# A residual block on eight cores: the first h blocks in single transfers, x transposed inside waits, and the right output half gathered in one PSUM bank

## The chip, the cores and the metric

The program runs on all 8 cores of one Trainium2 chip (two dies, cores 0 to 3 and 4 to 7). The time is that of the slowest core, in device microseconds (us). In the profile PE is TensorE (matmuls, with PEld for its loads of the stationary operand), DVE is VectorE, ACT is ScalarE, POOL is GpSimd, and SP is SyncE, which here issues the loads.

## The reference

One layer of a streaming encoder, with 1024 rows of 1024 channels, all float32. Shortened:

```
xn   = rmsnorm(x, norm_mix_g)
proj = xn @ w_in                       # 1024 x 2048: h, gate_b, gate_c, v
y    = concat(gate_b * conv3(gate_c * h), pooled_and_mapped(v))
x    = x + y @ w_out                   # 1024 x 1024
xn   = rmsnorm(x, norm_mlp_g)
hid  = square(relu(xn @ w_ff1))        # 1024 x 4096
x    = x + hid @ w_ff2                 # 4096 x 1024
out  = rmsnorm(x, norm_final_g)
```

The convolution and the pooling look back up to 16 rows.

## The kernel before

Each core computes 128 rows of the output and reads all weights (47 MB in all). The 16 rows ahead of its own (the halo) are computed again for h, c and v.

**Exact products from three rounded ones.** Every float32 weight block (128 rows by 512 columns, 256 KB) is split in two fp32r numbers: ACT writes `w_hi` (`split_hi`, L427), DVE writes `w_lo = raw - w_hi` (`split_lo`, L544). The activations are split likewise. TensorE then adds three products: hi by hi, lo by hi, hi by lo (L804). A piece of v, h or c costs two more matmuls a block for the halo rows (L852, L855).

**Order of the work.** The list `PIECES` orders everything: v and h (8 blocks each, in pieces of one or two blocks), c and b (pieces of four), the output projection `out`, then eight chunks of ff1 and ff2. Piece numbers index that list. `TRANSFERS` groups pieces to one DMA each; SP issues them in that order, a load waiting until DVE has split what lay in its place of the ring `raw` (32 blocks). ACT and DVE split piece after piece; between the splits their queues hold the other steps, each written out at a piece number (`if n == ...`). The split blocks lie in a ring of 20 blocks. TensorE takes the pieces in the same order. All waits are semaphores; no scheduler moves anything.

**The start.** Piece 0 comes with the `head` transfer (with the first two column blocks of x transposed), pieces 1, 2 (h's blocks 0 and 1, one transfer of 512 KB), 3 and 4 follow. The other six blocks of x's transpose come in two transfers `x_t_rest` (blocks 2 and 3, then 4 to 7). TensorE transposes all eight blocks back to rows (L935) after piece 4 (`V_HALF`), for the residual and the mean square. The h pieces 7 and 8 share one transfer of 1 MB, piece 9 (the last of h) shares one of 1.5 MB with piece 10 (c's first four blocks).

**The gates.** Piece 14 is the first of `out`. In the middle of it TensorE transposes `b_sb` (L861), which ACT copies from PSUM (L440) once it has split piece 16 and copied `gate_parts` and `zt` and scaled the last tap (L484, L486, L490): in ACT's queue these stand behind `split_hi(16)`.

**The end.** The columns of the output come in a left and a right half of 512 (`wide(0)`, `wide(1)`), the right one in two quarters of 256 (`QUARTERS`). The left half's ff2 sums stay in one bank. The right half's sums of chunks 0 to 5 are read out and added to the residual x by DVE (L610); chunks 6 and 7 go in matmuls of 256 columns to two other banks (`BANK_LAST`, L819), the last piece split by columns. Since the block works on x rather than x normalised, DVE adds `x + inv_mean * sum` (L699 for the left half, L704 for each quarter). Squares are summed by ACT for the left half and the first quarter (L525), by DVE for the second (L711). The root (L529), three small steps (L722, L725, L728) and the last multiplications (L732, L533) follow, then three stores.

Of the kernel before, what the change touches and what calls it, by code (L numbers as in the profile page):

```python
# [8 lines left out]
P = 128  # L9
# [26 lines left out]
Piece = namedtuple("Piece", "kind c n k0 nk quarter", defaults=[None])  # L36
# [13 lines left out]
def pieces():  # L50

    out = [Piece("v", 0, 0, 0, 1), Piece("v", 0, 0, 1, 1), Piece("h", 0, 0, 0, 2), Piece("v", 0, 0, 2, 1), Piece("v", 0, 0, 3, 1)]
# [14 lines left out]
    out += ff2_pieces(CHUNKS - 1)[:-1] + [Piece("ff2", CHUNKS - 1, 1, 2, 1, quarter) for quarter in range(2)]  # L67
# [21 lines left out]
LONG_TRANSFERS = range(64, 96)  # L89
# [53 lines left out]
BANK_LAST = (0, 2)  # L143
# [32 lines left out]
def build(nc):  # L176
# [12 lines left out]
    with ExitStack() as ctx:  # L189
# [28 lines left out]
        assert nc.sbuf_base % 256 == 0  # L218
        zt = sb("zt", [P, JB, LOOK_BACK + T])
# [42 lines left out]
        quarter_done, all_but_last_added = sem("quarter_done"), sem("all_but_last_added")  # L262
        last_squared = sem("last_squared")
# [37 lines left out]
        y_hi, y_lo = left_hi, left_lo  # L301

# [33 lines left out]
        def _(sp):  # L336
# [11 lines left out]
            load(2)  # L348

# [5 lines left out]
            load(3)  # L355
            load(4)
            load_x_t_rest(1)
            for t in range(V_HALF + 1, TRANSFER_OF[H_END + 1] + 1):
                load(t)
# [57 lines left out]
        def _(act):  # L417
# [29 lines left out]
            split_hi(2)  # L447
            activations_hi(0, REST_PARTS[0])
            split_hi(3)
            split_hi(4)  # L450
            activations_hi(0, REST_PARTS[1])
            split_hi(5)
            split_hi(V_END)

            for n in range(V_END + 1, len(PIECES)):
# [66 lines left out]
            for i, at in enumerate((wide(0), QUARTERS[0])):  # L522
                act.wait_ge(added, i + 1)
                act.wait_ge(squared, 3 + i)
                nc.scalar.activation(squares[:, at], x[:, at], ACT.Square,  # L525
                                     accum_out=sumsq[:, 4 + i:5 + i]).then_inc(squared, 1)
            act.wait_ge(part_mean_ready, 2)
            act.wait_ge(last_squared, 1)
            nc.scalar.activation(root[:, 2:3], sumsq[:, 6:7], ACT.Sqrt, scale=0.25 / D,  # L529
                                 bias=part_mean[:, 2:3]).then_inc(root_ready, 1)  # L530
# [8 lines left out]
        def _(dve):  # L539
# [57 lines left out]
            split_lo(2)  # L597
            activations_lo(0, REST_PARTS[0])
            split_lo(3)
            split_lo(4)  # L600
            activations_lo(0, REST_PARTS[1])
            split_lo(5)
            split_lo(V_END)

            for n in range(V_END + 1, len(PIECES)):
                split_lo(n)
                if n == FF2_END[CHUNKS - 3][1] + 2:
                    dve.wait_ge(inv_mean_ready, 2)
                    dve.wait_ge(piece_done, FF2_END[CHUNKS - 3][1] + 1)
                    nc.vector.scalar_tensor_tensor(x[:, wide(1)], psum[BANK_FF2[1]][:, :], inv_mean[:, 2:3],  # L610
                                                   x[:, wide(1)], ALU.mult, ALU.add).then_inc(all_but_last_added, 1)
# [72 lines left out]
                if n == FF1_END[4] + 2:  # L684
# [5 lines left out]
                    nc.vector.reciprocal(inv_mean[:, 2:3], meansq[:, 2:3]).then_inc(inv_mean_ready, 1)  # L690
# [348 lines left out]
```

## Time and profile before

| | us |
|---|---|
| timed runs (three) | 160.1, 160.31, 160.63; median 160.31 |
| the profiled execution's own time | 160.48 |
| its span on the slowest core (core 5) | 158.6 |
| spans of the eight cores | 157.4 to 158.6 |
| loads over the span | 300 GB/s, 47.09 MB |

The span runs from the first to the last instruction; the time also holds what lies around it, 1.9 us here. Times in the rows are from the span's start. Busy shares are means over stages with different limits, so each stage is read by what its waits end on.

### The profile page before, as it was taken

What the parts mean: (1) busy time and instruction counts of PE and PEld (TensorE: products, weight loads), DVE (VectorE), ACT (ScalarE), POOL (GpSimd) and SP (SyncE); (2) the same over time, 40 slices, a digit from 0 to 9 for tenths busy, and PEclk for the clock granted to TensorE, in tenths of its full rate; (3) what the DMA queues carried; (4) which work ended last, traced back from release to release, by engine and by line L of the source; (5) the groups of instructions that cost most, each with busy time, mean ns of one, the idle gap of its engine ahead of it and who ended that gap; (6) DMA issues with size and microseconds to landing.
All of it is one profiled execution on the core that took longest, in us unless ns stands there. A gap on an engine that the chain in (4) does not pass through costs nothing.

```text
span 158.6 us, 2607 instructions; the slowest of 8 cores (157.4 to 158.6 us)
## 1 busy us (share of the span) xinstructions
PE 148.9 (94%) x710; PEld 122.1 (77%) x710; DVE 127.8 (81%) x154; ACT 116.7 (74%) x151; POOL 11.8 (7%) x26
## 2 busy tenths in 40 slices
PE   6989989999999999999999999999999999999930
PEld 6758856888878888788888888888888888889820
DVE  0657476978888989999996996999896689999852
ACT  3377258699798929598789959797786899797331
POOL 4384006000000000000000000000000000000020
PEclk9999999999999999999999999999999999999997
DMA  5899999999999999999999999999999999992003
GB/s 145 222 301 333 328 319 352 345 347 329 353 333 341 351 355 331 351 351 331 335 312 353 333 331 314 327 353 314 351 335 331 353 354 329 333 343 101 0 0 132
DMA packets 8077, 47.77 MB, mean 301 GB/s; under 512 B 896, under 2 KB 1280, under 8 KB 3968
## 3 DMA queue, kind: packets, MB, share of 16 engines
q1 hardware_dynamic: 7920, 47.35, 89.0%
q10 hardware_dynamic: 144, 0.26, 0.4%
q8 instruction: 6, 0.10, 0.3%
q14 instruction: 7, 0.06, 0.1%
HBM read 47.09 MB, written 0.52 MB: 300 GB/s over the span
## 4 chain that ended last, share of the span: by engine, by line
PE 80%; DMA 9%; DVE 3%; SPq 3%; ACT 2%; issue 1%; DVEq 0%; ACTq 0%
PE bank L804 67%; DMA raw<-weights 9%; PE bank L819 3%; PE bank L861 3%; SPq L344 2%; PE bank L852 2%; PE bank L855 2%; ACT w_hi L427 1%; DVE x_rows L615 1%; DVE w_lo L544 1%; SPq L352 1%; PE bank L888 1%; PE bank L897 1%; PE bank L886 1%; PE bank L917 1%
## 5 line engine op out<-in xcount | busy, mean ns | idle before, releaser
L544 DVE TENSOR_TENSOR w_lo<-raw,w_hi 128x1024 fp32r<-128x1024 f32 (+2 forms) x79 | 103.1, 1344 | 17.2 <-ACT w_hi L427 16.4
L427 ACT ACTIVATE w_hi<-raw 128x1024 fp32r<-128x1024 f32 (+2 forms) x79 | 87.3, 1149 | 15.2 <-DMA raw<-weights 12.8
L804 PE MATMUL bank<-w_hi,xt_hi 128*128 128x512 f32 x104 | 32.9, 406 | 0.9 <-ACT w_hi L427 0.9
L804 PE MATMUL bank<-w_lo,xt_hi 128*128 128x512 f32 x104 | 31.9, 396 | 0.7 <-DVE w_lo L544 0.6
L804 PE MATMUL bank<-w_hi,xt_lo 128*128 128x512 f32 x104 | 31.3, 391 | 0.0
L804 PEld LDWEIGHTS bank<-w_lo,xt_hi 128*128 128x128 f32 x104 | 19.1, 188 | 6.8 <-issue 3.0
L804 PEld LDWEIGHTS bank<-w_hi,xt_lo 128*128 128x128 f32 x104 | 19.5, 188 | 4.3
L804 PEld LDWEIGHTS bank<-w_hi,xt_hi 128*128 128x128 f32 x104 | 18.6, 190 | 5.0 <-issue 1.9
L804 PE MATMUL bank<-w_lo,left_hi 128*128 128x512 f32 x64 | 19.4, 391 | 0.0
L804 PE MATMUL bank<-w_hi,left_hi 128*128 128x512 f32 x64 | 19.3, 392 | 0.0
L804 PE MATMUL bank<-w_hi,left_lo 128*128 128x512 f32 x64 | 19.2, 392 | 0.0
L804 PEld LDWEIGHTS bank<-w_hi,left_lo 128*128 128x128 f32 x64 | 11.9, 188 | 2.5
L804 PEld LDWEIGHTS bank<-w_lo,left_hi 128*128 128x128 f32 x64 | 11.9, 188 | 2.5
L804 PEld LDWEIGHTS bank<-w_hi,left_hi 128*128 128x128 f32 x64 | 11.9, 188 | 2.4
L413 POOL TENSOR_TENSOR mixer<-x_rows,mixer 128x512 f32<-128x512 f32 x1 | 1.3, 1292 | 122.5 <-DVE x_rows L699 122.5
L509 ACT ACTIVATE mixer<-bank 128x512 f32<-128x512 f32 x8 | 4.7, 593 | 5.0 <-PE bank L804 4.9
L852 PE MATMUL bank<-w_hi,halo_t 128*128 128x512 f32 x24 | 7.5, 394 | 0.0
L855 PE MATMUL bank<-w_lo,halo_t 128*128 128x512 f32 x24 | 7.4, 390 | 0.0
L867 PE MATMUL bank<-ones 128*128 128x128 f32 x20 | 4.6, 428 | 1.5 <-DVE ones L589 1.5
L512 ACT ACTIVATE hid<-mixer 128x512 f32<-128x512 f32 x8 | 5.1, 632 | 0.6
L867 PEld LDWEIGHTS bank<-ones 128*128 128x128 f32 x20 | 4.3, 331 | 1.4 <-issue 1.4
L852 PEld LDWEIGHTS bank<-w_hi,halo_t 128*128 128x128 f32 x24 | 4.5, 188 | 1.1
(105 smaller groups left out, 106.0 us busy)
## 6 DMA issues: line engine op xcount, KB each, us to landing
raw<-weights SPq DMA_DIRECT2D x27, 1024.0 KB, 19.6
raw<-weights SPq DMA_DIRECT2D x4, 2048.0 KB, 15.4
raw<-weights SPq DMA_DIRECT2D x12, 512.0 KB, 20.1
raw<-weights SPq DMA_DIRECT2D x1, 1536.0 KB, 17.4
raw<-weights SPq DMA_DIRECT2D x5, 256.0 KB, 7.6
raw<-head SPq DMA_DIRECT2D x1, 480.0 KB, 3.7
pool_map_head_sb<-pool_map_head SPq DMA_DIRECT2D x1, 320.0 KB, 17.6
raw<-x_t_rest SPq DMA_DIRECT2D x1, 256.0 KB, 8.4
```

Source lines behind the costliest of these rows:

```text
L344: sp.dma_start(raw[:, in_raw(group.start, group.stop)], source(group)).then_inc(raw_landed[t % LANDINGS], 16)
L352: sp.dma_start(front_and_raw[:, at], x_t_rest_in[:, at]).then_inc(x_t_rest_landed[i], 16)
L427: nc.scalar.activation(w_hi[:, in_split(n)], raw[:, in_raw(n, n + 1)], ACT.Copy).then_inc(w_hi_ready, 1)
L509: nc.scalar.activation(relu[c % 2], psum[BANK_FF1[c % 2]][:, :], ACT.Relu).then_inc(relu_ready, 1)
L512: nc.scalar.activation(hid[:, c % 2, :], relu[c % 2], ACT.Square).then_inc(hid_ready, 1)
L544: nc.vector.tensor_tensor(w_lo[:, in_split(n)], raw[:, in_raw(n, n + 1)], w_hi[:, in_split(n)].bitcast(F32), ALU.subtract).then_inc(w_lo_r ...
L804: done = nc.tensor.matmul(target(p), stationary, moving, start=first and i == 0, stop=last and i == 3 * p.nk - 1)
L819: done = nc.tensor.matmul(psum[BANK_LAST[q]][:, 0:QUARTER], block_of(p, kk)[activations == "lo"], (w_lo if weights == "lo" else w_hi)[:, a ...
L852: nc.tensor.matmul(psum[BANK_HALO[p.kind]][:, :], halo_t[:, p.k0 + kk, :], w_hi[:, split_block(n, kk)], start=first and kk == 0, stop=False)
L855: done = nc.tensor.matmul(psum[BANK_HALO[p.kind]][:, :], halo_t[:, p.k0 + kk, :], w_lo[:, split_block(n, kk)], start=False, stop=last and ...
L861: last = nc.tensor.transpose(psum[bank][:, j * T:(j + 1) * T], src[:, j * P:(j + 1) * P], ident[:, :])
L867: nc.tensor.matmul(psum[BANK_WARM][:, 0:P], ones[:, :], ones[:, :], start=True, stop=True)
```

## The change

Four things change.

1. h's first two blocks become two pieces of one block, with one transfer each. The later h pieces keep two blocks each but have a transfer of their own, and c's first piece too. All pieces from 2 on have a number higher by one in the new kernel; `TRANSFERS` has 51 entries in place of 50.
2. The eight transposes of x (L923 now) are spread: two before piece 2, two inside piece 3, four before piece 6.
3. `LONG_TRANSFERS` reaches from block 96 to block 112: the blocks 96 to 111 come in two transfers of eight blocks (2 MB) in place of four of four.
4. The right half of the output stays in one bank from chunk 0 to the end, in matmuls of 512 columns. Its residual is added by TensorE: ACT and DVE write the two fp32r parts of `x * meansq` (in `halo_t`, no longer needed), and `add_residual` multiplies each with the identity in fp32r. The bank then holds the new x times `meansq`. ACT squares it straight from PSUM with `inv_mean` as its scale, the last multiplications read PSUM, and `gain` of that half is scaled by `inv_mean` beforehand. DVE's L610, both L704, L711 and one small addition go.

```diff
-    out = [Piece("v", 0, 0, 0, 1), Piece("v", 0, 0, 1, 1), Piece("h", 0, 0, 0, 2), Piece("v", 0, 0, 2, 1), Piece("v", 0, 0, 3, 1)]
+    out = [Piece("v", 0, 0, 0, 1), Piece("v", 0, 0, 1, 1), Piece("h", 0, 0, 0, 1), Piece("h", 0, 0, 1, 1), Piece("v", 0, 0, 2, 1), Piece("v", 0, 0, 3, 1)]
...
-    out += ff2_pieces(CHUNKS - 1)[:-1] + [Piece("ff2", CHUNKS - 1, 1, 2, 1, quarter) for quarter in range(2)]
+    out += ff2_pieces(CHUNKS - 1)[:-1] + [Piece("ff2", CHUNKS - 1, 1, k0, 1) for k0 in (2, 3)]
...
-LONG_TRANSFERS = range(64, 96)
+LONG_TRANSFERS = range(64, 112)
...
-    out = [range(n, n + 1) for n in range(V_END + 1)]
-    out += [range(V_END + 1, V_END + 3), range(V_END + 3, H_END + 2)]
-    first = H_END + 2
+    out = [range(n, n + 1) for n in range(B_END + 1)]
+    first = B_END + 1
...
                         nc.scalar.activation(squares[:, wide(half)], x[:, wide(half)], ACT.Square,
                                              accum_out=sumsq[:, 2 + half:3 + half]).then_inc(squared, 1)
+                    nc.scalar.activation(one[:, :], ident[:, :], ACT.Copy).then_inc(one_ready, 1)
+                if n == FF1_END[4] + 4:
+                    act.wait_ge(mean_step, 2)
+                    nc.scalar.activation(residual_hi, x[:, wide(1)], ACT.Copy, scale=meansq[:, 2:3]).then_inc(residual_hi_ready, 1)
...
+            act.wait_ge(half_done, 1)
+            act.wait_ge(inv_mean_ready, 2)
+            nc.scalar.activation(squares[:, wide(1)], psum[BANK_FF2[1]][:, :], ACT.Square, scale=inv_mean[:, 2:3],
+                                 accum_out=sumsq[:, 5:6]).then_inc(squared, 1)
+            act.wait_ge(squared, 5)
+            act.wait_ge(part_mean_ready, 1)
+            nc.scalar.activation(root[:, 2:3], sumsq[:, 5:6], ACT.Sqrt, scale=0.25 / D,
+                                 bias=part_mean[:, 1:2]).then_inc(root_ready, 1)
...
-                if n == FF2_END[CHUNKS - 3][1] + 2:
-                    dve.wait_ge(inv_mean_ready, 2)
-                    dve.wait_ge(piece_done, FF2_END[CHUNKS - 3][1] + 1)
-                    nc.vector.scalar_tensor_tensor(x[:, wide(1)], psum[BANK_FF2[1]][:, :], inv_mean[:, 2:3],
-                                                   x[:, wide(1)], ALU.mult, ALU.add).then_inc(all_but_last_added, 1)
...
+                    nc.vector.tensor_scalar_mul(gain[:, wide(1)], gain[:, wide(1)], inv_mean[:, 2:3]).then_inc(gain_scaled, 1)
+                if n == FF1_END[4] + 4:
+                    dve.wait_ge(residual_hi_ready, 1)
+                    nc.vector.scalar_tensor_tensor(residual_lo, x[:, wide(1)], meansq[:, 2:3], residual_hi.bitcast(F32),
+                                                   ALU.mult, ALU.subtract).then_inc(residual_ready, 1)
...
-            for i, at in enumerate(QUARTERS):
-                dve.wait_ge(quarter_done, i + 1)
-                nc.vector.scalar_tensor_tensor(x[:, at], psum[BANK_LAST[i]][:, 0:QUARTER], inv_mean[:, 2:3],
-                                               x[:, at], ALU.mult, ALU.add).then_inc(added, 1)
-
...
-            nc.vector.scalar_tensor_tensor(squares[:, QUARTERS[1]], x[:, QUARTERS[1]], 1.0, x[:, QUARTERS[1]], ALU.mult, ALU.mult,
-                                           accum_out=sumsq[:, 6:7]).then_inc(last_squared, 1)
...
-                nc.vector.scalar_tensor_tensor(result[:, at], x[:, at], final_rstd[:, :], gain[:, at],
+            for i, at in enumerate(QUARTERS):
+                nc.vector.scalar_tensor_tensor(result[:, at], psum[BANK_FF2[1]][:, i * QUARTER:(i + 1) * QUARTER],
+                                               final_rstd[:, :], gain[:, at],
                                                ALU.mult, ALU.mult).then_inc(scaled, 1)
...
+            def add_residual():
+
+                pe.wait_ge(one_ready, 1)
+                pe.wait_ge(residual_ready, 1)
+                for part in (residual_hi, residual_lo):
+                    nc.tensor.matmul(psum[BANK_FF2[1]][:, :], one[:, :], part, start=False, stop=False)
...
-                    for landed in x_t_rest_landed:
-                        pe.wait_ge(landed, 16)
-                    for k in range(KB):
...
+            pe.wait_ge(ident_ready, 1)
+            transpose_x(range(PAIR))
             for n in range(2, len(PIECES)):
                 p = PIECES[n]
                 if n == V_HALF + 1:
+                    transpose_x_rest(1)
...
+                if n == 3:
+                    products(n, lambda: transpose_x_rest(0), 2)
+                    halo_products(n).then_inc(piece_done, 1)
...
+                if n == FF1_END[5]:
+                    add_residual()
```

What moves is shown at two places of TensorE's queue and at one of ACT's. First TensorE's start, from the halo products of pieces 0 and 1 to the first v piece of two blocks, in the kernel before (`raw` with `ident` is a transpose of x; `halo_t` a halo product):

```order
L804 MATMUL bank<-w_hi,xt_hi 128x512 x2
L804 MATMUL bank<-w_hi,xt_lo 128x512 x2
L804 MATMUL bank<-w_lo,xt_hi 128x512 x2
L852 MATMUL bank<-w_hi,halo_t 128x512 x2
L855 MATMUL bank<-w_lo,halo_t 128x512 x2
...
L935 MATMUL bank<-ident,raw 128x128 x8
L804 MATMUL bank<-w_hi,xt_hi 128x512 x2
```

The same place in the new kernel:

```order
L923 MATMUL bank<-ident,raw 128x128 x2
L804 MATMUL bank<-w_hi,xt_hi 128x512
...
L804 MATMUL bank<-w_hi,xt_lo 128x512
L923 MATMUL bank<-ident,raw 128x128 x2
L804 MATMUL bank<-w_lo,xt_hi 128x512
...
L923 MATMUL bank<-ident,raw 128x128 x4
L804 MATMUL bank<-w_hi,xt_hi 128x512 x2
```

The first h work starts with one block rather than two, and the transposes stand at three places rather than one; their number is the same.

Second, the last matmuls of TensorE, from the last piece of the left half on, before:

```order
L804 MATMUL bank<-w_lo,xt_hi 128x512 x2
L819 MATMUL bank<-w_hi,xt_hi 128x256 x4
L819 MATMUL bank<-w_hi,xt_lo 128x256 x4
L819 MATMUL bank<-w_hi,xt_hi 128x256 x2
L819 MATMUL bank<-w_hi,xt_lo 128x256 x2
L819 MATMUL bank<-w_lo,xt_hi 128x256 x4
L819 MATMUL bank<-w_hi,xt_hi 128x256 x2
L819 MATMUL bank<-w_hi,xt_lo 128x256 x2
L819 MATMUL bank<-w_lo,xt_hi 128x256 x4
```

and in the new kernel:

```order
L804 MATMUL bank<-w_lo,xt_hi 128x512 x2
L824 MATMUL bank<-w_hi,xt_hi 128x512 x2
L824 MATMUL bank<-w_hi,xt_lo 128x512 x2
L824 MATMUL bank<-w_hi,xt_hi 128x512
L824 MATMUL bank<-w_hi,xt_lo 128x512
L824 MATMUL bank<-w_lo,xt_hi 128x512 x2
L824 MATMUL bank<-w_hi,xt_hi 128x512
L824 MATMUL bank<-w_hi,xt_lo 128x512
L824 MATMUL bank<-w_lo,xt_hi 128x512 x2
```

24 matmuls of 256 columns became 12 of 512; the same happened to the two right pieces of chunk 6.

Third, the end of ACT's queue, before and then after:

```order
L525 ACTIVATE mixer,sumsq<-x_rows 128x512 [waits added,squared]
L525 ACTIVATE mixer,sumsq<-x_rows 128x256 [waits added,squared]
L529 ACTIVATE root<-sumsq,part_mean 128x1 [waits part_mean_ready,last_squared]
L533 ACTIVATE mixer<-mixer,final_rstd 128x512 [waits gained,final_rstd_ready]
L535 DMA out<-mixer 128x512 [waits scaled_first]
```

```order
L531 ACTIVATE mixer,sumsq<-x_rows 128x512 [waits added,squared]
L534 ACTIVATE mixer,sumsq<-bank,inv_mean 128x512 [waits half_done,inv_mean_ready]
L538 ACTIVATE root<-sumsq,part_mean 128x1 [waits squared,part_mean_ready]
L542 ACTIVATE mixer<-mixer,final_rstd 128x512 [waits gained,final_rstd_ready]
L544 DMA out<-mixer 128x512 [waits scaled_first]
```

The second square is now 512 columns from PSUM and waits for TensorE (`half_done`); before it was 256 columns and waited for DVE, as did the root.

## Rows read from the trace of the kernel before

**Rows 1.** The page: each engine's busy time in us (share of the span) and instructions.

```profile
PE 148.9 (94%) x710; PEld 122.1 (77%) x710; DVE 127.8 (81%) x154; ACT 116.7 (74%) x151; POOL 11.8 (7%) x26
```

**Rows 2.** Spans and granted clocks of two cores.

```profile
core 4: 157.8 us, clock 0.995
core 5: 158.6 us, clock 0.994
```

**Rows 3.** The chain that ended last, in order of time: start, us, what.

```profile
77.93 10.94 PE bank L804 x48
...
143.47 2.87 PE bank L819 x24
```

**Rows 4.** The timeline of the start, core 5: start, us, instruction, [idle before <-releaser].

```profile
8.60 1.06 ACT L427 ACTIVATE w_hi<-raw 128x1024 fp32r<-128x1024 f32 x1 [1.60 <-DMA raw<-weights]
...
9.80 0.70 PE L804 MATMUL bank<-w_hi,xt_hi 128*128 128x512 f32 x2 [0.58 <-ACT w_hi L427]
...
14.87 1.04 PE L935 MATMUL bank<-ident,raw 128*128 128x128 f32 x8
15.05 1.23 DVE L544 TENSOR_TENSOR w_lo<-raw,w_hi 128x1024 fp32r<-128x1024 f32 x1 [0.85 <-ACT w_hi L427]
...
16.67 0.62 PE L804 MATMUL bank<-w_lo,xt_hi 128*128 128x512 f32 x2
...
19.61 2.01 ACT L427 ACTIVATE w_hi<-raw 128x1024 fp32r<-128x1024 f32 x2 [3.13 <-DMA raw<-weights]
...
20.82 0.70 PE L804 MATMUL bank<-w_hi,xt_hi 128*128 128x512 f32 x2 [0.34 <-ACT w_hi L427]
...
24.98 0.70 PE L804 MATMUL bank<-w_lo,xt_hi 128*128 128x512 f32 x2 [0.31 <-DVE w_lo L544]
...
29.10 1.07 PE L804 MATMUL bank<-w_hi,xt_hi 128*128 128x512 f32 x4
```

**Rows 5.** Windows, core 5: busy us by engine, clock, DMA share, GB/s.

```profile
5.00:10.00 5.00, 4.42 (x17) 2.77 (x16) 2.69 (x7) 2.67 (x6) 2.60 (x10) 1.00 0.95 261
10.00:15.00 5.00, 4.84 (x22) 3.64 (x22) 4.19 (x9) 3.74 (x8) 3.53 (x6) 1.00 1.04 336
```

**Rows 6.** The timeline of ACT around piece 16, core 4.

```profile
44.20 1.92 ACT L427 ACTIVATE w_hi<-raw 128x2048 fp32r<-128x2048 f32 x1 [0.32 <-DMA raw<-weights]
...
47.96 0.67 ACT L440 ACTIVATE mixer<-bank,rstd 128x512 f32<-128x512 f32 x1
```

**Rows 7.** The timeline of PE inside piece 14, core 4.

```profile
48.81 0.60 PE L861 MATMUL bank<-ident,mixer 128*128 128x128 f32 x4
```

**Rows 8.** The same place, core 5.

```profile
49.68 0.60 PE L861 MATMUL bank<-ident,mixer 128*128 128x128 f32 x4
```

**Rows 9.** The timeline from 94 us on, core 5; the last three are of piece 52.

```profile
94.88 0.60 ACT L509 ACTIVATE mixer<-bank 128x512 f32<-128x512 f32 x1 [1.96 <-PE bank L804]
...
110.39 2.01 ACT L427 ACTIVATE w_hi<-raw 128x1024 fp32r<-128x1024 f32 x2 [0.73 <-DMA raw<-weights]
...
111.63 1.23 DVE L544 TENSOR_TENSOR w_lo<-raw,w_hi 128x1024 fp32r<-128x1024 f32 x1 [0.26 <-PE bank L804]
...
114.62 0.62 PE L804 MATMUL bank<-w_hi,xt_hi 128*128 128x512 f32 x2
```

**Rows 10.** The timeline of the end, core 5.

```profile
145.66 2.10 ACT L427 ACTIVATE w_hi<-raw 128x1024 fp32r<-128x1024 f32 x3 [0.82 <-DMA raw<-weights]
...
150.33 0.64 ACT L525 ACTIVATE mixer<-x_rows 128x512 f32<-128x512 f32 x1 [2.57 <-DVE x_rows L699]
...
150.87 0.19 ACT L525 ACTIVATION_READ_ACCUMULATOR mixer<-x_rows 128x1 f32 x1
...
151.32 0.64 PE L819 MATMUL bank<-w_lo,xt_hi 128*128 128x256 f32 x4
151.83 0.88 DVE L704 SCALAR_TENSOR_TENSOR x_rows<-bank,inv_mean,x_rows 128x256 f32<-128x256 f32 x2 [1.65 <-PE bank L819]
...
153.48 0.29 ACT L529 ACTIVATE root<-sumsq,part_mean 128x1 f32<-128x1 f32 x1 [0.50 <-DVE part_mean L715]
```

More of the change, by code:

```diff
@@ L301, in build @@
         y_hi, y_lo = left_hi, left_lo
+        residual_hi, residual_lo = (halo_t[:, blocks_of(i).start:blocks_of(i).stop, :].rearrange("p k t -> p (k t)") for i in range(NH))
         def hidden(c, lo):
@@ L348, in _ @@
             load(2)
+            load(3)
             def load_x_t_rest(i):
@@ L354, in _ @@
             load_x_t_rest(0)
-            load(3)
             load(4)
+            load(V_HALF)
             load_x_t_rest(1)
-            for t in range(V_HALF + 1, TRANSFER_OF[H_END + 1] + 1):
+            for t in range(TRANSFER_OF[V_HALF] + 1, TRANSFER_OF[H_END + 1] + 1):
                 load(t)
@@ L520, in _ @@
                                              ACT.Copy).then_inc(hid_hi_ready, 1)
[L522 to L530, printed above, removed]
+            act.wait_ge(added, 1)
+            act.wait_ge(squared, 3)
+            nc.scalar.activation(squares[:, wide(0)], x[:, wide(0)], ACT.Square, accum_out=sumsq[:, 4:5]).then_inc(squared, 1)
+            act.wait_ge(half_done, 1)
[6 more added lines that the diff above has]
+                                 bias=part_mean[:, 1:2]).then_inc(root_ready, 1)
             act.wait_ge(gained, 1)
@@ L806, in products, with last_pass @@
                 return done
-            def quarter_pass(n, q, step):
+            def add_residual():
[3 more added lines that the diff above has]
+                    nc.tensor.matmul(psum[BANK_FF2[1]][:, :], one[:, :], part, start=False, stop=False)
+            def last_pass(n, step):
                 p = PIECES[n]
-                blocks = 2 if p.quarter is not None else p.nk
                 if step == "hi lo":
@@ L816, in quarter_pass @@
                 activations, weights = step.split()
-                for kk in range(blocks):
-                    at = split_block(n, 0, kk * QUARTER, QUARTER) if p.quarter is not None else split_block(n, kk, q * QUARTER, QUARTER)
-                    done = nc.tensor.matmul(psum[BANK_LAST[q]][:, 0:QUARTER], block_of(p, kk)[activations == "lo"],
-                                            (w_lo if weights == "lo" else w_hi)[:, at],
-                                            start=p.c == CHUNKS - 2 and p.k0 == 0 and kk == 0 and step == "hi hi",
-                                            stop=p.quarter == q and kk == blocks - 1 and step == "hi lo")
-                return done
-            def quarters_of(n):
-                for step in ("hi hi", "lo hi", "hi lo"):
-                    for q in range(len(QUARTERS)):
-                        done = quarter_pass(n, q, step)
+                for kk in range(p.nk):
+                    done = nc.tensor.matmul(target(p), block_of(p, kk)[activations == "lo"],
+                                            (w_lo if weights == "lo" else w_hi)[:, split_block(n, kk)], start=False,
+                                            stop=n == len(PIECES) - 1 and step == "hi lo")
                 return done
@@ L925, in transpose_hidden, with transpose_x, transpose_x_rest @@
                 transpose_blocks(BANK_HID[c % 2], hid[:, c % 2, :], hid_transposed)
+            def transpose_x(blocks):
+                for k in blocks:
+                    done = nc.tensor.transpose(psum[BANK_ROWS[k // JB]][:, k % JB * P:(k % JB + 1) * P], x_t(k), ident[:, :])
+                    if k % JB == JB - 1:
+                        done.then_inc(rows_transposed, 1)
+            def transpose_x_rest(i):
+                pe.wait_ge(x_t_rest_landed[i], 16)
+                transpose_x(REST_PARTS[i])
+            pe.wait_ge(ident_ready, 1)
+            transpose_x(range(PAIR))
             for n in range(2, len(PIECES)):
@@ L1012, in streamed @@
             w, at = {"out": (wout, p.n * WIDE), "ff1": (ff1, p.c * WIDE), "ff2": (ff2, p.n * WIDE)}[p.kind]
-        if p.quarter is not None:
-            rows, at = slice((p.c * JB + p.k0) * P, (p.c * JB + p.k0 + 2) * P), at + p.quarter * QUARTER
-            return rows_by_partition(w[rows, at:at + QUARTER])
         return rows_by_partition(w[rows, at:at + WIDE])
```

59 lines of the change are left out of this document (23 added, 36 removed).

## The prediction

> **What bounds the kernel now.** I read the page first, then the cores, the chain that ended last, the timelines of start and end, and last the place where the cores differ. The page says TensorE: 148.9 of 158.6 us [rows 1]. The chain agrees for the long middle: one stretch of it is 48 matmuls of 512 columns in 10.94 us, with nothing else in it [rows 3], so 0.228 us each is the pace, and what is not waiting there can't be shortened by earlier weights alone. ACT and DVE run ahead of it: piece 52 has its high half begun at 110.39, its low half at 111.63, and TensorE comes to it at 114.62 [rows 9].
>
> Time is therefore to be had in three places only: where TensorE waits near the start, in what it multiplies, and after its last matmul.
>
> The start waits for loads. TensorE begins h's first piece at 9.80 after ACT's split, which waited 1.60 us for a load of two blocks; later ACT waits 3.13 us for the 1 MB transfer, so TensorE reaches h's next piece at 20.82 after a wait, and the low half of piece 8 at 24.98, after a DVE that is late [rows 4]. c begins at 29.10 on core 5.
>
> The cores aren't alike. Core 5 is slowest by 0.8 us over core 4 [rows 2]. And core 4 is held by something else: ACT waits there for the transfer of piece 16 until 44.20, and its queue then runs without a break to the copy of b, done at 47.96 + 0.67 = 48.63 [rows 6], which TensorE transposes from 48.81 [rows 7]. On core 5 the same transposes begin at 49.68 [rows 8]. So core 4 is there on the heels of the loads, core 5 is 0.87 us behind.
>
> **The change, part by part.** The sum is made against the profiled execution, 160.48; the median of the timed runs is 160.31, 0.17 less.
>
> *Start, TensorE's side.* The number of matmuls and transposes is the same. h's first block is a load of its own, so TensorE starts it right behind the halo products rather than at 9.80, and the transposes (1.04 us in one lump at 14.87) fill time that was waited. What stops the advance is the first v piece of two blocks: its low half is ready at 15.05 + 1.23 = 16.28, and its low product began at 16.67 [rows 4]. In the new kernel that product can begin at about 16.35, no earlier, as the bytes ahead of it are the same. From there to c there are 46 matmuls (6 of this piece, 10 in each of four), 46 x 0.228 = 10.5, and I allow 0.35 for the halo's small matmul and its wait: c could begin at 27.2, against 29.10, if h's loads no longer end late. They should not: 1 MB in one transfer held up the blocks that were there first; as two of 512 KB the first needs, at the 336 GB/s of 10 to 15 us [rows 5], 1.6 us, and lands near 17, where it is wanted at 20. Core 5 would gain 1.9.
>
> *Start, the loads' side.* The advance lasts only as far as the loads allow. Core 4's transposes of b stay at 48.81, since the transfer of piece 16 has the same bytes ahead of it as before. With core 5 free, core 4 is the slowest: from 49.68 to 48.81, so **-0.87**. Bounds: 0, if the load comes later by that much; -1.9, if the run's landings are better than core 4's here. I take -0.87, the only case whose both ends have rows.
>
> *DMA issues.* SP issues one load more in the start; each is far ahead of its landing, and nothing is moved past another queue. 256 KB loads are slower, though: 261 GB/s in 5 to 10 us, where they prevail, against 336 in 10 to 15 [rows 5]. Two of them in place of one of 512 KB: 0.52 MB x (1/261 - 1/336) = 0.45 us later for all behind, at most. I put the likeliest at 0, for the earlier window also has the queue's filling in it, and keep 0.45 for the range.
>
> The Trainium skill (DMA: Bandwidth & Descriptors, section Bandwidth) speaks against this part: transfers should be batched to 1 MiB or more to get three quarters of the peak, and it lists 64 KB at 138 and 1 MB at 341 GB/s. By that rule all of the finer loads would cost, not only the two smallest. The trace bears it out in part: 336 GB/s in a window made of 256 and 512 KB loads is no less than the skill's 1 MB figure, 261 in the window ahead of it is [rows 5]. It is a rival below.
>
> *Longer transfers in the middle.* The first half of each 2 MB transfer is signalled when the second has landed, 1.05 MB / 336 GB/s = 3.1 us later at most. ACT has 1.96 us idle there, waiting for TensorE's ff1 [rows 9], and TensorE is 114.62 - 110.39 - 1.05 = 3.2 us behind the high half [rows 9]. Together 5.1 covers 3.1: **0**. With that cover gone it would be up to 1.1 us for each of the two transfers.
>
> *Additions of ACT and DVE.* ACT gains a copy of the identity and a scaled copy of 512 columns (0.67, as the one with a scale of [rows 6]); DVE a scaling of 512 columns (at most the 0.88 of its two halves of 256 in [rows 10]) and the low part of the residual (0.88 by the same row). They lie at pieces 47 to 50, about 2 us in all on the busier DVE, inside the 3.2 us lead; queued behind them on both engines are the splits, and what is late next would be the splits of pieces 50 and 51, and ACT's next wait for a load (0.73 us, [rows 9]) takes back the rest. **0**; bound +0.5, if the lead is used up there. DVE loses as much at the end.
>
> *TensorE's products.* 24 narrow matmuls take 2.87 us, 0.1196 each [rows 3], and there are 48. 24 wide ones take 24 x 0.228 = 5.47 against 5.74: -0.27. The two residual products, no trace of them, but of the same shape and type as the others: 2 x 0.228 = +0.46. **+0.19**. Bounds: 0 (if TensorE were waiting then for loads), and +0.6 if fp32r with the identity ran at half pace.
>
> *The end.* TensorE's last matmul ends at 151.32 + 0.64 = 151.96; the root starts at 153.48, 1.52 later [rows 10]. Between lie the additions of both quarters, and two squares. New: ACT's square can start 0.11 after the matmul (the delay of L704 behind the first quarter), takes 0.67 with its scale [rows 6], 0.09 more for the accumulator (0.73 from 150.33 to 151.06 with a 0.64 square, [rows 10]), and 0.10 to the root: 0.97. **-0.55**. From the root on, everything is as before; the last multiplications read PSUM, as L704 did in the same 0.88 for two [rows 10]. Bounds: -0.3 to -0.7, if PSUM reads there differ by a quarter.
>
> Sum: -0.87 + 0.19 - 0.55 = -1.23. 160.48 - 1.23 = 159.25, and with the 0.17 off for the runs 159.1 us, 0.8% faster.
>
> **The rivals.**
>
> *Finer loads slow the stream.* TensorE's gain is capped by loads, so any delay of them counts in full. With the 0.45 from above the start brings 0.42: 159.5. If all 2.1 MB of h, which now come in 256 and 512 KB loads, ran at 261 rather than 336 GB/s, all behind would be 1.8 us late: core 4's gates at 50.6, 0.9 behind where core 5's were. 160.31 + 0.93 - 0.36 = 160.9, slower. It decides from a delay of 1.23 on; beyond 1.7 it is measurably slower. For it: the low rate of the first 10 us. Against: the DMA share is 1.04 at 10 to 15 us, with 256 and 512 KB loads in it [rows 5].
>
> *The start's gain doesn't show.* Core 5 was slowest in this execution by 0.8 over core 4 [rows 2]; if timed runs are mostly set by cores like core 4, only end and products count: 160.31 - 0.36 = 159.95, not to be told from no change.
>
> *The whole start's gain shows.* If the landing of piece 16 was late on core 4 by chance: -1.9 rather than -0.87 gives 158.1. But the last loads then press: ACT waits for one until 145.66 [rows 10], three splits take 2.1, and so TensorE could end no more than some 3 us earlier; loads between may be nearer, so I think of 158.4.
>
> *A new wait in the middle*, at pieces 38 to 52, from longer transfers or the added steps: +0.5 to +1, thus 159.6 to 160.1.
>
> **How the numbers follow.** The measurement tells about 0.3% (0.48 us) from no change, so faster is below 159.83, slower above 160.79. My forecast (158.7 to 159.5) 0.42; whole start's gain 0.14; finer loads at their small price or a small new wait, still under 159.83, 0.18; end alone, or a wait that eats the start, 0.16; loads truly slower, or several stalls, 0.10. That makes faster 0.74, same 0.16, slower 0.10. The range takes in the bounds of start and middle: 158.3 to 160.1; the forecast's own is 158.7 to 159.5.
>
> **What the new profile would show.** Right: c begins near 27.2 on all cores; no wait before the second h pieces; TensorE waits for ACT's copy of b inside piece 15, after a wait of ACT for the load of piece 17; the root starts about 1.0 us after the last matmul; the residual products stand in a row at 0.23 us. Wrong: a new wait of TensorE for a split around 94 to 118 us; the loads' windows of the first 30 us below 320 GB/s; the b transposes of the slowest core still at 49.5 or later. I would be wrong in sign if the weights' stream lost more than 1.2 us by smaller loads.

## The result, and the profile after

The changed kernel is slower: 161.92 us median against 160.35 for the kernel before, timed side by side (17 runs each), ratio 1.0078 with a 95% interval of 1.0059 to 1.0097. The forecast was 159.1. Runs in which cores of one die had a lower granted clock (here one, at 174.62), and two other outliers (162.65 in start only, 162.4 in late issue), are left out of every ratio in this document, though not of the medians. The profiled execution took 161.05, with a span of 159.1.

The page after, the line that answers to [rows 1]:

```profile
PE 149.5 (94%) x688; PEld 120.2 (76%) x688; DVE 127.7 (80%) x151; ACT 118.4 (74%) x154; POOL 10.2 (6%) x26
```

The two cores of [rows 2], after:

```profile
core 4: 158.0 us, clock 0.991
core 5: 159.1 us, clock 0.988
```

Nothing in these lines shows a loss of more than 1 us; it is a matter of where the engines stand. The start first, in the timeline of core 5, against [rows 4]:

```profile
9.77 0.47 PE L804 MATMUL bank<-w_hi,xt_hi 128*128 128x512 f32 x1
...
14.89 1.23 DVE L553 TENSOR_TENSOR w_lo<-raw,w_hi 128x1024 fp32r<-128x1024 f32 x1 [0.77 <-ACT w_hi L429]
...
16.26 0.70 PE L804 MATMUL bank<-w_lo,xt_hi 128*128 128x512 f32 x2
...
19.97 0.62 PE L804 MATMUL bank<-w_hi,xt_hi 128*128 128x512 f32 x2
...
27.20 1.07 PE L804 MATMUL bank<-w_hi,xt_hi 128*128 128x512 f32 x4
```

The waits of 0.58, 0.34 and 0.31 us are gone, and c begins at 27.20 instead of 29.10. The transposes of b, against [rows 8]:

```profile
48.00 0.63 PE L855 MATMUL bank<-ident,mixer 128*128 128x128 f32 x4
```

They begin 1.68 us earlier. That is core 5, which was the latest of the eight in the profile before. Over the eight cores the mean start of c went from 28.26 to 27.31, and that of the transposes of b from 48.87 to 48.17: the gain of a typical core is 0.95 and then 0.70 us, about half of core 5's. It is lost from 91 us on, in the stretch of [rows 9]; the timeline of core 5 after:

```profile
91.93 1.06 ACT L429 ACTIVATE w_hi<-raw 128x1024 fp32r<-128x1024 f32 x1 [2.65 <-DMA raw<-weights]
...
92.89 0.58 ACT L526 ACTIVATE left_hi<-bank 128x512 fp32r<-128x512 f32 x1
93.16 1.23 DVE L553 TENSOR_TENSOR w_lo<-raw,w_hi 128x1024 fp32r<-128x1024 f32 x1 [1.93 <-PE bank L804]
...
93.62 0.70 PE L804 MATMUL bank<-w_hi,left_hi 128*128 128x512 f32 x2 [0.53 <-ACT left_hi L526]
...
103.74 1.24 DVE L688 STREAM_TRANSPOSE mixer<-raw 128x1024 f32<-128x1024 f32 x1
...
108.32 0.72 ACT L512 ACTIVATE halo_t<-x_rows,meansq 128x512 fp32r<-128x512 f32 x1 [0.56 <-DVE meansq L596]
...
108.60 0.49 DVE L698 TENSOR_SCALAR mixer<-mixer,inv_mean 128x512 f32<-128x512 f32 x1
...
109.00 2.35 DVE L553 TENSOR_TENSOR w_lo<-raw,w_hi 128x1024 fp32r<-128x1024 f32 x2
...
110.16 2.94 ACT L429 ACTIVATE w_hi<-raw 128x1024 fp32r<-128x1024 f32 x3
...
110.37 0.70 PE L804 MATMUL bank<-w_lo,left_hi 128*128 128x512 f32 x2 [0.31 <-DVE w_lo L553]
...
118.19 0.61 PE L813 MATMUL bank<-halo_t,one 128*128 128x512 f32 x2
```

Two things are to be seen. ACT waits 2.65 us for the first 2 MB transfer, and behind that split in its queue stands the conversion of the hidden activations (L526), which TensorE needs for the same piece: it waits 0.53 for it. Then DVE, which has lost its lead, gets its transposes of `gain`, the mean, the new scaling of `gain` and the new residual part between the splits. ACT's new step waits 0.56 for DVE's mean; two older steps stand behind it, and the split of the next piece begins at 110.16. TensorE waits 0.31 for DVE's low split. The residual products are the last row: two, 0.46 us to the start of the next matmul (118.65).

The end, against [rows 10]:

```profile
152.49 0.61 PE L824 MATMUL bank<-w_lo,xt_hi 128*128 128x512 f32 x2
153.26 0.69 ACT L534 ACTIVATE mixer<-bank,inv_mean 128x512 f32<-128x512 f32 x1 [1.14 <-PE bank L824]
153.84 0.19 ACT L534 ACTIVATION_READ_ACCUMULATOR mixer<-bank,inv_mean 128x1 f32 x1
...
154.18 0.29 ACT L538 ACTIVATE root<-sumsq,part_mean 128x1 f32<-128x1 f32 x1
```

The root starts 1.08 us after the last matmul (153.10), before 1.52. What it gives is smaller than what the middle takes.

### The profile page after: what moved, and what is told of

Read it like the earlier page. It is cut to its first block, busy times and chain, and to the rows that moved or that the text cites. A ratio compares the mean times of both kernels' runs of the same rounds, so it can differ in the third digit from the quotient of the medians.

```text
span 159.1 us, 2556 instructions; the slowest of 8 cores (158.0 to 159.1 us)
## 1 busy us (share of the span) xinstructions
PE 149.5 (94%) x688; PEld 120.2 (76%) x688; DVE 127.7 (80%) x151; ACT 118.4 (74%) x154; POOL 10.2 (6%) x26
## 4 chain that ended last, share of the span: by engine, by line
PE 51%; DMA 26%; DVE 8%; issue 6%; ACT 6%; DVEq 1%; ACTq 0%; SPq 0%
PE bank L804 38%; DMA raw<-weights 23%; DVE w_lo L553 6%; PE bank L846 3%; PE bank L849 3%; ACT w_hi L429 3%; DMA raw<-head 3%; PE bank L855 2%; PE bank L824 2%; PE bank L882 1%; PE bank L891 1%; ACT mixer L507 1%; PE bank L880 1%; ACT left_hi L482 1%; PE bank L923 1%
## 5 line engine op out<-in xcount | busy, mean ns | idle before, releaser
L804 PE MATMUL bank<-w_hi,xt_hi 128*128 128x512 f32 x108 | 33.9, 402 | 0.6 <-DVE xt_hi L601 0.4
L804 PE MATMUL bank<-w_lo,xt_hi 128*128 128x512 f32 x108 | 33.2, 394 | 0.3 <-DVE w_lo L553 0.2
L804 PE MATMUL bank<-w_hi,xt_lo 128*128 128x512 f32 x108 | 32.7, 391 | 0.0
L804 PEld LDWEIGHTS bank<-w_lo,xt_hi 128*128 128x128 f32 x108 | 20.0, 188 | 5.8 <-issue 1.8
L804 PEld LDWEIGHTS bank<-w_hi,xt_lo 128*128 128x128 f32 x108 | 20.3, 188 | 4.4
L804 PEld LDWEIGHTS bank<-w_hi,xt_hi 128*128 128x128 f32 x108 | 19.5, 188 | 4.4 <-issue 1.0
L526 ACT ACTIVATE left_hi<-bank 128x512 fp32r<-128x512 f32 x6 | 3.5, 581 | 2.7 <-PE bank L855 2.7
L706 DVE TENSOR_TENSOR left_lo<-bank,left_hi 128x512 fp32r<-128x512 f32 x6 | 4.1, 686 | 1.6 <-ACT left_hi L526 1.6
```

Source lines behind the costliest of these rows:

```text
L526: nc.scalar.activation(hidden(c, False), by_block(psum[BANK_HID[c % 2]][:, :]), ACT.Copy).then_inc(hid_hi_ready, 1)
L706: nc.vector.tensor_tensor(hidden(c, True), by_block(psum[BANK_HID[c % 2]][:, :]), hidden(c, False).bitcast(F32), ALU.subtract).then_inc(hi ...
L804: done = nc.tensor.matmul(target(p), stationary, moving, start=first and i == 0, stop=last and i == 3 * p.nk - 1)
```

## The experiments

Eleven kernels, and the changed one again, are read in two ways. The first is the time, that of the slowest core; it moves by some tenths of a us between groups, so each stands beside the kernel before in its own group (160.71, 160.80, 160.28). The expectations name their theories by letters and say what each means where it first stands; their times in us were reckoned from a kernel before at 160.35 to 160.8, so what counts is the difference to it. The second is a table from the profiles: at which time, as a mean over the eight cores, TensorE began the piece that starts with a given block of the stream of weights (block numbers are the same in all kernels, piece numbers are not), as a difference to the kernel before:

```
block                24     60     96    104    112    120    128    152    168
before            40.27  68.23  93.80  99.60 105.17 110.97 116.52 133.91 145.44
after             -0.94  -0.70  -0.52  -0.09  -0.08  +0.99  +1.44  +1.53  +1.38
after, again      -0.64  -0.51  -0.44  +0.06  +0.07  +1.21  +1.67  +1.76  +1.61
start only        -0.80  -0.56  -0.55  -0.55  -0.55  -0.39  -0.39  -0.02  +0.12
long only         +0.01  +0.01  +0.05  +0.20  +0.24  +0.79  +0.80  +0.71  +0.71
bank only         -0.14  -0.14  -0.15  -0.15  -0.14  +0.29  +0.74  +0.71  +0.79
no long           -0.80  -0.50  -0.48  -0.47  -0.34  +0.60  +1.06  +1.17  +1.02
start, less       -0.66  -0.45  -0.45  -0.45  -0.45  -0.45  -0.45  -0.53  -0.54
before, less      +0.00  +0.03  +0.03  +0.03  +0.04  +0.03  +0.04  -0.05  -0.06
moved             -0.71  -0.40  -0.39  -0.39  -0.29  -0.00  +0.00  +0.18  +0.52
bank moved        -0.02  -0.02  -0.02  -0.02  -0.01  +0.00  -0.00  +0.04  +0.37
gain early        -0.25  -0.25  -0.25  -0.25  -0.25  -0.25  -0.26  -0.34  -0.01
start, gain early -0.28  -0.04  -0.03  -0.03  -0.04  +0.06  +0.06  +0.11  +0.45
late issue        -0.22  -0.20  -0.19  -0.19  -0.19  -0.20  -0.19  -0.28  -0.28
```

Kernels with the old start differ by up to 0.26 at block 24, those with the changed start by up to 0.30 (0.66 with start, gain early, where the clock of two cores fell), which is the scatter of one profile; what tells is how a line changes from column to column.

**The change in parts.** Four kernels, one group (kernel before: 160.71).

*Start only*: the kernel before with these lines and the queue orders that follow from them:

```diff
+    out = [..., Piece("h", 0, 0, 0, 1), Piece("h", 0, 0, 1, 1), ...]
...
+    out = [range(n, n + 1) for n in range(B_END + 1)]
...
+            transpose_x(range(PAIR))
```

> The kernel before with the start of the change alone (h's first blocks apart, finer transfers, spread transposes). Theory A, the loss is made in the middle by DVE's added steps and by the two longer transfers: the start's gain shows, c begins at about 27.2, and the time falls by 0.5 to 0.9 us, to 159.5 to 159.9. Theory B, the small transfers slow the whole stream, which shows in timed runs though not in the one profile: no gain or a loss, 160.4 to 160.9.

Measured: 160.84 against 160.71, ratio 1.0002 (0.9985 to 1.0019). The time says theory B (no gain), the profile shows another way to it: TensorE is 0.80 us early at block 24, 0.56 at 60, still 0.55 at 112, and has nothing left at 152. A third thing takes it, late.

*Long only*:

```diff
-LONG_TRANSFERS = range(64, 96)
+LONG_TRANSFERS = range(64, 112)
```

> The kernel before with blocks 96 to 111 in two transfers of 2 MB and nothing else changed. Theory A: TensorE comes to piece 38 about 1 us later than in the changed kernel, so less of the transfers' delay reaches it: +0 to +0.5 us, 160.35 to 160.9. Theory C, the long transfers are the whole loss: +1.5, 161.9.

Measured: 161.33, ratio 1.0040 (1.0014 to 1.0066), +0.6. Of theory A's kind, a little over its range; more than a third of the whole loss comes with no other part of the change. Core 0, the one that loses most before block 104:

```profile
92.38 1.06 ACT L427 ACTIVATE w_hi<-raw 128x1024 fp32r<-128x1024 f32 x1 [3.31 <-DMA raw<-weights]
...
94.07 0.70 PE L804 MATMUL bank<-w_hi,left_hi 128*128 128x512 f32 x2 [0.18 <-ACT left_hi L519]
94.99 0.70 PE L804 MATMUL bank<-w_lo,left_hi 128*128 128x512 f32 x2 [0.21 <-DVE w_lo L544]
```

The larger share (0.55) is lost later, between 112 and 120, with no added step. That DVE has not caught up there when the transposes of `gain` come is my reading of the timeline, not a test.

*Bank only*: all lines of the change on `BANK_FF2`, the residual and the end, nothing else.

> The kernel before with the right half in one bank and its residual by fp32r products, nothing else. Theory A: the added steps of DVE make TensorE wait at pieces 46 to 50 for about 1 us, products +0.2, end -0.6: +0.4 to +0.8, 160.8 to 161.2. Theories B and C: only the products and the end count, -0.4, 159.95.

Measured: 160.76 against 160.71, ratio 1.0009 (0.9993 to 1.0024). As a difference, +0.1, that lies between theory A (+0.4 to +0.8) and the other (-0.4), and fits neither. The table shows the parts: 0.43 lost between 112 and 120 and 0.45 from 120 to 128 (the products), against what the end gives. On core 5 the new scaling of `gain` stands right ahead of two splits, and TensorE waits for the first of them:

```profile
107.52 0.49 DVE L696 TENSOR_SCALAR mixer<-mixer,inv_mean 128x512 f32<-128x512 f32 x1
107.92 2.35 DVE L552 TENSOR_TENSOR w_lo<-raw,w_hi 128x1024 fp32r<-128x1024 f32 x2
...
109.28 0.70 PE L802 MATMUL bank<-w_lo,left_hi 128*128 128x512 f32 x2 [0.32 <-DVE w_lo L552]
```

*No long*: the changed kernel with `LONG_TRANSFERS = range(64, 96)`.

> The changed kernel with the blocks 96 to 111 in four transfers of 1 MB, as in the kernel before. Theory A: only the first of two losses in the middle goes, so 0.4 to 1.0 us less than the changed kernel's 161.9: 160.9 to 161.5. Theory C: all of the loss goes, 159.1 to 159.5. Theory B: no difference from the changed kernel, 161.9.

Measured: 161.01, ratio 1.0013 (0.9991 to 1.0036). Theories B and C are out; theory A is right in kind, though the time lies 0.2 to 0.3 above the kernel before and not the 0.55 to 1.15 that its range amounts to. What the long transfers cost on top of the other two parts is 1.0 us by the first measurement of the changed kernel (1.0078) and 0.6 by its repetition below (1.0053), so whether they cost more there than alone (0.6) is not shown. The ratios of the three parts (1.0002, 1.0040, 1.0009) add up to 1.0051, which is the repetition's value; the rest of the first one stays open. The table shows no more than a plain sum either: from block 60 to 168 the parts lose 0.68 (start), 0.70 (long) and 0.93 (bank), 2.31 together, and the changed kernel loses 2.08 and 2.12. The 0.94 lost here between 112 and 120 is the bank's 0.43 and about what the start had gained.

**Where the start's gain goes.** In the start-only kernel, core 2 loses most. Its timeline:

```profile
113.77 1.06 ACT L427 ACTIVATE w_hi<-raw 128x1024 fp32r<-128x1024 f32 x1 [1.61 <-DMA raw<-weights]
...
117.82 2.01 ACT L427 ACTIVATE w_hi<-raw 128x1024 fp32r<-128x1024 f32 x2 [1.56 <-DMA raw<-weights]
...
129.94 1.06 ACT L427 ACTIVATE w_hi<-raw 128x1024 fp32r<-128x1024 f32 x1 [0.75 <-DMA raw<-weights]
```

The same core of the kernel before waited less for the same loads:

```profile
114.79 2.01 ACT L427 ACTIVATE w_hi<-raw 128x1024 fp32r<-128x1024 f32 x2 [0.49 <-DMA raw<-weights]
118.29 2.01 ACT L427 ACTIVATE w_hi<-raw 128x1024 fp32r<-128x1024 f32 x2 [0.29 <-DMA raw<-weights]
```

And the queue of the loads, from 20 to 140 us on core 1 of the kernel before, has no room: packets, MB, share of the 16 DMA engines:

```profile
q1 hardware_dynamic: 5594, 40.42, 99.0%
```

That is theory D. Nor did the loads come sooner with the earlier start: the transfer of block 144 landed at 125.61 (mean of the cores) in the start-only kernel and at 125.16 in the kernel before. The test shortens four transfers, in the kernel with the changed start and in the kernel before. Of the four blocks of each, only two are loaded; the other two are split from old contents of the ring, so these two kernels compute wrong results and serve for their time alone:

```diff
+                if START[group.start] in range(96, 112):
+                    at, here = START[group.start] % RAW_BLOCKS * WIDE, (START[group.start] - 1) * P * WIDE
+                    sp.dma_start(raw[:, at:at + 2 * WIDE], weights[here:here + 2 * P * WIDE]...)
```

> The kernel with the changed start alone, and the four transfers of blocks 96 to 111 bring only half of their blocks (2 MB of 47 MB are not loaded; the other half is split from what lay in the ring, so that part of ff2 and ff1 is computed with wrong weights). Matmuls, splits and transfers keep their number. Theory D, the saturated stream of loads eats the start's gain late in the kernel (TensorE waits for loads at blocks 144 to 152): with 6 us less of stream ahead of that place the gain stays to the end, so this kernel is 0.7 to 1.0 us faster than the kernel before with the same transfers cut. Rival, the gain is lost otherwise (DVE's lead, or cores that vary from run to run): the two differ by less than 0.3 us.

> The kernel before with the same four transfers cut to half (2 MB not loaded, the same part wrong). Control for the run with the changed start. Theory D: TensorE hardly waits for late loads in the kernel before, so its time falls by 0 to 0.5 us, 160.2 to 160.7. Rival, the kernel before is held by the loads as well: it falls by more than 0.8 us.

Measured: 159.83 (9 runs), ratio 0.9935 (0.9911 to 0.9959), and 160.24, ratio 0.9958 (0.9939 to 0.9978). The kernel before gains 0.56, slightly above theory D's range: it is held by the loads a little too. Between the two kernels lie 0.41 us where there were none with the full stream; the intervals overlap slightly, but over all timed runs the mean span of a core is 157.29 (72 spans) against 157.79 (96), and in the table the 0.45 us of block 60 are all there at block 168. In the kernel with the changed start the transfer of block 144 now landed at 119.16. That is D in kind; its size is not the 0.7 to 1.0 I expected, since less than that was left at block 60.

**Where the added steps stand.** The residual parts go to where DVE's readout was, the products behind the right half of chunk 6, the scaling of `gain` behind DVE's last addition of the left half:

```diff
-                if n == FF1_END[4] + 4:
+                if n == FF2_END[CHUNKS - 3][1] + 2:
...
-                if n == FF1_END[5]:
+                if n == FF2_END[CHUNKS - 2][1]:
                     add_residual()
```

*Moved*: the no-long kernel with it.

> The changed kernel without the longer transfers and with the added steps moved: both residual parts to piece 72, where DVE's readout of the bank was, the residual products behind piece 74, the scaling of gain behind DVE's addition of the left half. Theory A, the steps cost because they stand where DVE is short of time: 0.5 to 0.8 us less than with the steps at pieces 48 to 50, 160.2 to 160.5. Rival, the place doesn't matter, the products and the wide end cost that: 160.9.

Measured: 160.69 against 160.80, ratio 0.9996 (0.9971 to 1.0021). By time alone it is undecided: the interval holds the kernel with the steps in their first place (1.0013) and theory A too. In the table the loss between 112 and 120 falls from 0.94 to 0.29, no more than the start had gained.

*Bank moved*: the bank-only kernel with it.

> The kernel before with the right half in one bank and its steps moved in the same way, start and transfers as before. Theory A: residual products +0.46, wide matmuls -0.27, end -0.64: 0.45 less than before, 160.2. Rival, the place doesn't matter: as with the steps at pieces 47 to 49, 160.8.

Measured: ratio 0.9987 (0.9953 to 1.0021). Of the ten runs in it six took 159.74 to 160.18 and four 161.03 to 162.10, which stays unexplained; by time alone it is undecided. The table is clear: nothing is lost up to block 152 (+0.04; bank only +0.71), and the +0.37 at 168 is the two products, which now stand there. TensorE ends 0.19 later than in the kernel before (mean of the cores, 151.41 against 151.22), and from there to the end are 6.19 us in place of 6.66. On core 5 DVE, with no scaling between them, makes five splits in a row and TensorE waits for none:

```profile
107.15 5.92 DVE L552 TENSOR_TENSOR w_lo<-raw,w_hi 128x1024 fp32r<-128x1024 f32 x5
```

The steps of ACT and of DVE were moved together, so which of them costs how much is not separated.

**The transposes of gain, and the best kernel.** In the bank-moved kernel, `if n == FF1_END[4]:` of DVE's transposes of `gain` becomes `if n == FF1_END[2]:`.

> The kernel before with one bank for the right half, its added steps moved (residual parts to where the readout was, scaling of gain to the end), and DVE's transposes of gain (1.24 us) two chunks earlier, at piece 29, where DVE waits 1.6 us for a load. Theory A, what costs is DVE's and the loads' lead around pieces 46 to 50: the mean of the cores falls below the kernel before by 0.4 to 0.6 us, the time by as much, to 160.2 to 160.4 beside 160.8. Rival, the transposes don't matter there: as without that step, 0.1 to 0.2 us faster than before.

Measured: 159.96 against 160.28, ratio 0.9981 (0.9968 to 0.9994). It is 0.3 us faster than the kernel before, a small gain but one that its interval holds clear of zero, and lies between the two expectations. The row in its new place, core 2:

```profile
78.88 1.24 DVE L686 STREAM_TRANSPOSE mixer<-raw 128x1024 f32<-128x1024 f32 x1
```

How much of that is due to the transposes and how much to the moved steps is not settled: the table shows no loss at 112 to 120 without them either. The same with the changed start:

> The same kernel with the changed start as well (transfers of blocks 96 to 111 of 1 MB). Theory D, the stream of loads holds what TensorE gains at the start: no faster than without the changed start, within 0.3 us. Rival, the start's 0.5 us adds to it: 159.7 to 159.9.

Measured: 160.41, ratio 1.0005 (0.9987 to 1.0022). No gain from the start, as theory D says, but some 0.4 slower than without it, more than D allows. In this profile two cores lost their gain before block 60 already, to a lower clock (last section); whether that explains the timed runs is open.

**The changed kernel again.**

> The changed kernel once more, unchanged, beside the kernels above on the same chip. If its loss is the kernel's and not the chip's: 0.9 to 1.5 us above the kernel before, the mean of the cores 0.7 us above. A second profile shows whether TensorE's waits at pieces 39 to 51 come back: 0.9 to 1.2 us more from block 112 to 120 than in the kernel before.

Measured (6 runs): 161.06, ratio 1.0053 (1.0037 to 1.0069), 0.8 above, just under my range and half of what the first measurement gave; mean span of a core 158.66 against 157.80. The second profile repeats the first column by column; from block 112 to 120 it loses 1.14. On core 5 ACT waits for the same transfer:

```profile
91.48 1.06 ACT L429 ACTIVATE w_hi<-raw 128x1024 fp32r<-128x1024 f32 x1 [3.13 <-DMA raw<-weights]
```

**Issued late or signalled late.**

```diff
+                if START[group.start] in (96, 104):
+                    freed = max(freed, freed_by(TRANSFERS[t + 1].stop - 1, RAW_BLOCKS))
```

> The kernel before; the two pairs of transfers that would be one transfer of 2 MB each stay apart, each with its own landing, but the first of a pair is issued only when the ring has room for both, as a 2 MB transfer is. Theory S, the long transfer costs because its first half is signalled only with the second: no loss here, 160.6 to 160.9. Theory I, it costs because it is issued later: as with the long transfers alone, 0.5 to 0.7 us slower than before.

Measured: 160.26 against 160.28, ratio 1.0007 (0.9992 to 1.0022), and no column of the table moves against its first. Theory S. The traces say why. In mean over the cores the transfer of block 96 was issued at 71.19 and landed at 87.11 in the kernel before; issued late, at 73.87, it landed at 86.81, no later; as the first half of 2 MB, issued at 74.08 (long only), it was signalled at 90.56. It waits in the queue for over ten us, so a later issue costs nothing, and a later signal does. On core 5 ACT has the split and the conversion done by 89.7, over 3 us ahead of the changed kernel:

```profile
89.12 0.57 ACT L521 ACTIVATE left_hi<-bank 128x512 fp32r<-128x512 f32 x1
```

## Why the prediction was wrong

*Start, TensorE's side.* Right in mechanism and number for core 5, the only core that it was reckoned for: low product at 16.26 (forecast 16.35), c at 27.20 (27.2). The other seven cores began c between 27.74 and 28.48 before, and the mean gained 0.95, not 1.9.

*Start, the loads' side: -0.87.* **This step failed**, and is the largest miss of the sum. At its place the number was near, for another reason: core 4's transposes of b didn't stay at 48.81 (48.10), core 5's came at 48.00, and the mean of the cores moved by 0.70, though the transfer of piece 16 landed no earlier (43.35 against 43.33 in mean). On two cores of the eight TensorE waited there for ACT's copy of b (0.48 and 0.25 us), as forecast. What failed is that I counted the gain to the end. The start alone gave a ratio of 1.0002; the gain went into loads that landed too late for it near blocks 112 to 152, and came back to the end when 2 MB were taken out of the stream. I had this under the rival of the whole start's gain and allowed 3 us there, from the one wait at 145; the places between I called "may be nearer" and did not read. They have waits of 0.3 to 0.5 us for a load in the kernel before already.

*DMA issues and finer loads: 0.* Right in the profiles. From 5 to 30 us core 5 loaded at 318 GB/s after, 311 with the start alone and 320 before; block 36 had landed at 40.31 (mean of the cores) with the finer loads alone and at 40.27 before. So the rule of the Trainium skill (DMA: Bandwidth & Descriptors, section Bandwidth), which spoke against this part, did not decide here; its table is for transfers issued from GpSimd, and these come from SyncE. (The prediction calls 336 GB/s no less than the 341 of that table; it is slightly less.)

*Longer transfers: 0.* **This step failed**: +0.6 alone, the largest cost of the three parts against the kernel before, and +0.6 to +1.0 in the changed kernel. The delay was nearly sized: the first half was signalled 3.4 to 3.9 us later (87.11 before; 90.56, 90.89 and 91.04 in the three profiles with 2 MB), and where ACT waited for it, it waited 1.6 to 3.3 us; I had said 3.1 at most. The cover was not there. The 1.96 us of ACT's idle time in [rows 9] is at 94.88, behind the conversion that TensorE waits for; and the 3.2 us of lead are those of piece 52, 16 us later. A cover must stand ahead of the late step in the same queue, at the same place. The Trainium skill (DMA: Bandwidth & Descriptors, section Why a DMA increments its semaphore by 16 and not by 1) says that each DMA engine adds its one to the semaphore only behind its own data; the late-issue kernel agrees: same bytes, same issue rule, two landings, and no loss (86.81 against 90.56).

*Added steps of ACT and DVE: 0.* **This step failed too.** Alone they cost 0.43 us between blocks 112 and 120 (bound given: 0.5). I had set 2 us of work against a lead of 3.2, which is that of piece 52, behind the place. Where the steps stand, 0.49 us of scaling was enough to make TensorE wait 0.32. A split of two blocks takes DVE 1.18 us (2.35 for two pieces), TensorE's six matmuls for it 6 x 0.228 = 1.37, so DVE wins back about 0.2 us a piece (my estimate). Moved, the same steps cost nothing up to block 152. In the changed kernel 1.07 were lost between these blocks, what was left of the start's gain among it.

*Products: +0.19.* Right: TensorE ends 0.19 later in the bank-moved kernel; the pair takes 0.46.

*End: -0.55.* Right in kind, -0.44 at the root on core 5 (1.08 against 1.52), -0.47 from the last matmul to the end in the bank-moved kernel (mean of the cores); ACT's square from PSUM starts 0.16 rather than 0.11 after the matmul.

The rival that came true is the new wait in the middle. It was priced at 159.6 to 160.1, on top of a start that keeps its gain; without that gain and with both causes at once it was 161.9, and 161.1 when measured again. Among the signs of being wrong, a new wait for a split around 94 to 118 us named the place.

## What to carry to other kernels

A time gained at the start of a kernel reaches its end only if every later stage can follow: read the share of the DMA queue over the whole stretch and the waits for loads at each stage, not only the last, before counting it. Merging two transfers delays the signal of the first by about the length of the second (3.4 us here), so look at what stands behind the waiting instruction in its own queue, and at the idle time in front of it, not behind. Added steps belong where their engine waits, or after the last work that it must deliver in time; of this change the one bank is worth keeping, with its steps so placed and the transposes of `gain` earlier (ratio 0.9981); without the latter its gain is not shown.

## What the runs showed of the hardware

The cores scatter, and the time is the slowest one's. Over the timed runs the spans have a standard deviation of 0.59 to 0.72 us in the four kernels with the changed start and 1 MB transfers (start only, no long, moved, start with gain early), against 0.43 to 0.55 for the kernel before in the three groups; but of the kernels with the old start, bank moved had 0.60 and long only 0.64, and with the changed start, start less had 0.42 and the changed kernel 0.65 at first and 0.43 when repeated. So that the changed start scatters more is not shown. But scatter counts: a mean that is 0.05 us worse (no long, 158.14 against 158.09) became 0.24 in the slowest core's. Why they scatter stays open.

On 7 of the 112 cores profiled, TensorE's granted clock fell to its lower level (1.2 in place of 2.4 GHz) for about 3.4 us near the start. In the case shown TensorE had before that stood idle for 1.48 us, waiting for the first load, and then been busy for parts of the time. Windows of core 5 of the moved kernel: length, TensorE's busy time, clock, DMA share, GB/s:

```profile
5.00:6.00 1.00, 0.82 (x6) 1.00 0.50 80
6.00:7.00 1.00, 0.00 (x0) 1.00 0.86 279
7.00:8.00 1.00, 0.47 (x2) 1.00 0.98 311
8.00:9.00 1.00, 1.00 (x4) 0.92 1.05 324
9.00:10.00 1.00, 1.00 (x3) 0.50 1.02 254
```

That core came to block 24 at 41.14, the seven others between 38.63 and 40.17. It was seen with either start, on five of 56 cores with the changed one and two of 56 with the old, too few to tell them apart, and it is one more reason why a gain there may not be a gain of the slowest core.
